# Sample attention: the value product with V as the stationary operand, written transposed, without the transposes back

## The diff under test

For a sample, the product with V is turned round: 128 channels of V are the stationary operand, and the 16 probability columns of the two heads that own these channels the moving one. Four such groups (`c`), each accumulated over four pages and the new rows, fill 64 columns of bank 7 with channels on partitions. ScalarE takes the own-head parts from there to `QKV` in two copies. The tile `RS`, the function `turn_back`, the second evacuation `sample_result`, and the semaphores `sb_done` and `sb_evac` with all their waits are gone; the norm's wait on `exp_done` is kept under a guard.

```diff
                 if i is None:
                     pe.wait_ge(pta_ready, na + 2)
                     pe.wait_ge(vr_in, 80 * (h + 1))
-                    for g in range(NPAGE + 1):
-                        kw = P if g < NPAGE else NQ
-                        mm = pe.matmul(PS[0:64, 7, :], PT[0:kw, u % 2, 64 * g:64 * g + 64], VR[0:kw, g, :], start=(g == 0), stop=(g == NPAGE))
+                    for c in range(HT):
+                        for g in range(NPAGE + 1):
+                            kw = P if g < NPAGE else NQ
+                            mm = pe.matmul(PS[:, 7, 16 * c:16 * c + 16], VR[0:kw, g, c * P:(c + 1) * P],
+                                           PT[0:kw, u % 2, 64 * g + 16 * c:64 * g + 16 * c + 16], start=(g == 0), stop=(g == NPAGE))
                     mm.then_inc(pv_done, 1)
                     return
-            def turn_back(s):
-
-                pe.wait_ge(att_evac, SMP[s] + 2)
-                pe.wait_ge(exp_done, WIDE[s] + 3)
-                for c in range(HT):
-                    mm = pe.transpose(PS[:, 2, 64 * c:64 * c + 64], RS[:, c * P:(c + 1) * P], IDN[0:64, 0:64])
-                mm.then_inc(sb_done, 1)
-
             def conv_norm(c, s_in, s_res, wide):
 
-                pe.wait_ge(exp_done, wide + 3)
-                pe.wait_ge(sb_evac, (wide + 2) // 10)
+                if wide >= 0:
+                    pe.wait_ge(exp_done, wide + 3)
                 norm_product(ONES_H, YSA, s_in, s_res, c, 2)
-                if n % 10 == 0 and n:
-                    turn_back(n // 10 - 1)
             def result(u, h, i, m, n, na, nb):
                 act.wait_ge(pv_done, u + 2)
                 if i is None:
-                    act.copy(RS[:], PS[0:64, 7, :]).then_inc(att_evac, 1)
+                    for h2 in range(2):
+                        src = PS[HD * h2:HD * (h2 + 1), 7, 0:64].rearrange("p (c x) -> p c x", x=16)[:, :, 8 * h2:8 * h2 + NQ]
+                        last = act.activation(QKV[HD * h2:HD * (h2 + 1), 0:HT, TP + h * NQ:TP + (h + 1) * NQ], src, ACT.Copy)
+                    last.then_inc(att_evac, 1)
-            def sample_result(s):
-                act.wait_ge(sb_done, s + 1)
-                for h2 in range(2):
-                    src = PS[HD * h2:HD * (h2 + 1), 2, 8 * h2:8 * h2 + 320].rearrange("p (c x) -> p c x", x=80)[:, :, 0:NQ]
-                    last = act.activation(QKV[HD * h2:HD * (h2 + 1), 0:HT, TP + s * NQ:TP + (s + 1) * NQ], src, ACT.Copy)
-                last.then_inc(sb_evac, 1)
-                if n % 10 == 0 and n:
-                    sample_result(n // 10 - 1)
```

More of the change, by code:

```diff
@@ L179, in build @@
         assert o <= A0 + 12 * T * 4
-        RS, o = at("RS", B0 + 10 * T * 4, [64, HALF])
         KS1, o = at("KS1", A0 + 12 * T * 4, [P, 2, TP], F32R)
@@ L275, in build @@
         ta_done, tb_done, pta_ready, ptb_ready = sem("ta_done"), sem("tb_done"), sem("pta_ready"), sem("ptb_ready")
-        pv_done, att_evac, sb_done, sb_evac = sem("pv_done"), sem("att_evac"), sem("sb_done"), sem("sb_evac")
+        pv_done, att_evac = sem("pv_done"), sem("att_evac")
         lfr_in, lfs_in, sel_in, cs_ready, cq_ready, sel_ready = (
@@ L477, in _ @@
             for k in range(KT):
-                if k == 6:
-                    sp.wait_ge(sb_evac, NS)
                 residual(k)
@@ L838, in scores @@
                     pe.wait_ge(la_copy, min(h // 2, NC))
-                if i == 8 and h:
-                    pe.wait_ge(sb_evac, h)
                 pe.wait_ge(exp_done, u + 1)
@@ L1288, in _ @@
             act.wait_ge(att_evac, 1 + NU)
-            act.wait_ge(sb_evac, NS)
             mix_high(2, QKV)
```

## The computation

```python
k_all = jnp.concatenate([k_past, k], axis=1)      # 512 + 8 keys of each sample
v_all = jnp.concatenate([v_past, v], axis=1)
c_all = jnp.cumsum(jnp.concatenate([lf_past, lf], axis=1), axis=1)
att = fox_attend(q, c_all[:, past:], pos_s_q, k_all, v_all, c_all, pos_s_k)

def fox_attend(q, c_q, pos_q, k, v, c_k, pos_k):
    s = jnp.einsum('bqhd,bkhd->bhqk', q, k) * (HEAD_DIM_B ** -0.5)
    bias = c_q - c_k                              # per head, query, key
    p = jax.nn.softmax(jnp.where(mask, s + bias, -jnp.inf), axis=-1)
    return jnp.einsum('bhqk,bkhd->bqhd', p, v)
```

## The kernel as it stood

| | before |
|---|---|
| median of 3 runs | 2767.14 us |
| the profiled execution | 2763.57 us, its span 2761.9 us |
| mean granted TensorE clock in it | 0.982 |
| TensorE matmul busy | 2639.9 us (96%), 15605 records |
| TensorE weight load busy | 2513.8 us (91%), 15605 records |
| VectorE / ScalarE / GpSimd busy | 49% / 27% / 15% |
| TensorE's share of the chain that ended last | 91% |

### One profiled run, no edit

The page is one execution under the profiler, slowest core; times in us unless marked ns, Lnnn a source line. Parts: engine busy times, 40 slices in busy tenths (PEclk is TensorE's granted clock), DMA queues, the critical chain, the costliest instruction groups (busy, mean ns, idle before and its releaser), DMA issues.

```text
span 2761.9 us, 38352 instructions
## 1 busy us (share of the span) xinstructions
PE 2639.9 (96%) x15605; PEld 2513.8 (91%) x15605; DVE 1341.3 (49%) x1990; ACT 732.3 (27%) x1250; POOL 412.8 (15%) x415
## 2 busy tenths in 40 slices
PE   8999699998899999999999999999999999999996
PEld 7999476668899999999999999988999999999995
DVE  4788654547763333333334644577433333333355
ACT  4110355544341111111111531225211111111114
POOL 3299122223200000000002200032000000000023
PEclk9999799999999999999999999999999999999998
DMA  7210411221021111111111131121111111111101
GB/s 230 50 31 31 134 55 62 69 81 63 16 62 39 46 40 46 47 46 47 36 41 46 51 100 46 36 102 39 46 47 47 42 36 46 47 39 39 47 16 65
DMA packets 165325, 152.55 MB, mean 55 GB/s; under 512 B 8609, under 2 KB 140049, under 8 KB 165144
## 3 DMA queue, kind: packets, MB, share of 16 engines
q1 hardware_dynamic: 157632, 133.92, 16.1%
q0 software_dynamic: 6208, 15.94, 1.8%
q10 hardware_dynamic: 1320, 0.24, 0.1%
HBM read 131.43 MB, written 18.93 MB: 54 GB/s over the span
## 4 chain that ended last, share of the span: by engine, by line
PE 91%; DVE 5%; issue 2%; ACT 1%; DMA 1%; SPq 0%; DVEq 0%; POOL 0%; ACTq 0%
PE PS L688 26%; PE PS L689 26%; PE PS L690 26%; PE PS L914 3%; PE PS L904 1%; PE PS L893 1%; PE PS L847 1%; PE PS L864 1%; PE PS L851 1%; DVE SPR L1610 1%; DVE AL L1504 1%; DVE RSD L1787 1%; PE PS L702 0%; PE PS L703 0%; PE PS L873 0%
## 5 line engine op out<-in xcount | busy, mean ns | idle before, releaser
L688 PE MATMUL PS<-AH,WHI 128*128 128x368 f32 x3360 | 1123.3, 334 | 34.4 <-DVE Y L1850 13.4
L689 PE MATMUL PS<-AL,WHI 128*128 128x368 f32 x3360 | 1116.2, 332 | 0.0
L690 PE MATMUL PS<-AH,WLO 128*128 128x368 f32 x3360 | 1112.4, 331 | 0.0
L688 PEld LDWEIGHTS PS<-AH,WHI 128*128 128x128 f32 x3360 | 636.2, 189 | 44.2 <-DVE Y L1850 16.0
L689 PEld LDWEIGHTS PS<-AL,WHI 128*128 128x128 f32 x3360 | 635.3, 189 | 3.0 <-issue 0.8
L690 PEld LDWEIGHTS PS<-AH,WLO 128*128 128x128 f32 x3360 | 635.7, 189 | 0.0
L1880 DVE TENSOR_TENSOR HF<-S,PS 128x368 f32<-128x368 f32 x132 | 70.9, 537 | 698.5 <-ACT S L1127 698.5
L688 PE MATMUL PS<-HH,WHI 128*128 128x368 f32 x1056 | 350.2, 332 | 3.3 <-DVE Y L1891 3.2
L689 PE MATMUL PS<-HL,WHI 128*128 128x368 f32 x1056 | 349.9, 331 | 0.0
L690 PE MATMUL PS<-HH,WLO 128*128 128x368 f32 x1056 | 349.6, 331 | 0.0
L1891 DVE TENSOR_TENSOR Y<-Y,PS 128x368 f32<-128x368 f32 x480 | 251.6, 536 | 156.5 <-PE PS L690 156.5
(11 more groups left out here) (255 smaller groups left out, 2295.0 us busy)
## 6 DMA issues: line engine op xcount, KB each, us to landing
RAW<-in_w_ffn_gate SPq DMA_DIRECT2D x44, 512.0 KB, 4.0
RAW<-in_w_ffn_up SPq DMA_DIRECT2D x44, 512.0 KB, 4.9
RAW<-in_w_ffn_down SPq DMA_DIRECT2D x44, 512.0 KB, 3.5
RAW<-in_w_in_even SPq DMA_DIRECT2D x20, 512.0 KB, 4.9
Y<-x_spill SPq DMA_DIRECT2D x16, 552.0 KB, 5.3
KR<-in_cache_k SPq DMA_DIRECT2D x32, 256.0 KB, 3.2
VR<-in_cache_v SPq DMA_DIRECT2D x32, 256.0 KB
RAW<-in_w_in_odd SPq DMA_DIRECT2D x16, 512.0 KB, 4.9
```

What stands on the lines that cost most here:

```text
L688: pe.matmul(out, wh, xh, start=first, stop=False)
L689: pe.matmul(out, wh, xl, start=False, stop=False)
L690: return pe.matmul(out, wl, xh, start=False, stop=last)
```

## Measured

The edit cost 0.86% of the run time.

The changed kernel takes 2789.91 us (median of 4 runs, 2787.41 to 2792.42) where the kernel before takes 2765.81 us (median of 4). The ratio is 1.0086, with a 95% interval of 1.0068 to 1.0103: slower by 24 us.

The account below looks back on a forecast made before the run. The prediction took TensorE to bound the kernel and summed 2767 - 5.5 (cheaper products) + 12 (clock falls) = 2773 us. It forecast 2772 us, with a range of 2758 to 2784 us.

Parts of the forecast that it names:

- TensorE bounds the stage, and its time reaches the end: Attention stage: TensorE, busy 96% of the span, carries the chain, so its time added or saved per sample reaches the end.
- Forty records at 0.107 us, the price of their weight load, make 4.3 us, so a sample saves 0.7 us: Sample's value product: forty records cost 4.3 us, replacing 4.97 us of old product and transposes back; about 0.7 us saved.
- The clock will fall in nearly every sample, as behind the first one before: Behind sample products: narrow 16-column streams lower the granted clock in seven more samples, at 1.7 us each, 12 us in all.
- -5.5 us for cheaper products: Value products of all eight samples: about 0.7 us saved in each, 5.5 us together.
- +12 us for the clock: Stretches behind the sample products: seven more clock falls, costing 12 us together.
- the strongest way to the other side: Sample products: back-to-back weight loads hold the clock at 1.00, saving 5.5 and 1.7 us in full, giving 2760 us.

## Afterwards

### Why the prediction missed: the clock was named, and its price was less than half

**The main cause.** The kernel became 24 us slower because TensorE's granted clock fell to its lower level (0.50, that is 1.2 GHz) in or behind every one of the eight sample products, where it had fallen behind one. Over the eight products and the 10 us behind each, 34.1 us of full-speed time were lost (9.2 us in the products, 24.9 us behind them), against 1.7 us by the one fall before, and the attention stage ended 28.5 us later. What makes the clock fall is that the twenty turned matmuls stream few columns behind each 128-column weight load. This was shown by changing only that: with 128 streamed columns in place of 16, and the same weight loads, the same number of records and copies of the same size, the clock fell once, for 1.7 us, and the kernel took 2768.6 us, against 2789.9 us with 16 columns. With 64 columns it took 2791.0 us, with 16 in the first half and 128 in the second 2789.2 us.

**"TensorE bounds the stage, and its time reaches the end" was right at full clock.** With the old product cut into four pieces and nothing else changed, each sample costs 0.93 us more. The start of the work behind the attention moved from 634.71 to 639.79 us, by 5.1 us. That is eight times 0.93, less the 1.7 us of one clock fall that this run did not have, less 0.7 us by which its first product began earlier. Of the time lost at low clock some 5 us did not reach the end of the stage, as the clock's part below shows.

**"Forty records at 0.107 us, the price of their weight load, make 4.3 us, so a sample saves 0.7 us" was wrong.** At full clock the new product took 5.07 us where 4.57 + 0.39 = 4.96 us went, 0.1 us more. The weight load was priced nearly right (0.11 us), but it is not all. Starts of successive weight loads in the trace, in us, from the last 128-row loads of one channel group into the next one:

```
                          128-row       to 8 rows   8-row   to 128 rows
turned, 16 columns        0.112 0.112   0.219       0.108   0.212
turned, 128 columns       0.111 0.112   0.312       0.109   0.305
old, cut in four pieces   0.109 0.109   0.308       0.055   0.303
```

Four pages have 128 rows each, the new tokens have 8, and going to the 8-row load and back costs about 0.1 us each way at 16 streamed columns and 0.2 at 128. The way back to 128 rows is also the start of the next channel group, and no run separates the two. The old product went to the short load once; the turned one does so in each of its four channel groups: 40 x 0.107 + 4 x 2 x 0.1 = 5.1 us, as measured. The old one took ten records at 0.43 us and 0.3 us beside them. So even with a perfect clock there was nothing to gain. The Trainium skill, "TensorE: Matmul & The Clock Gate", section "Step-by-step: what each phase is for", says that a weight load's time goes with its columns and not with its rows. The trace agrees for steady streams with few streamed columns: 0.053 us a record for 64 weight columns, 0.11 for 128, and 0.108 us between two 8-row loads of 128 columns. It adds the 0.1 to 0.2 us at each change between 128 and 8 rows.

**"The clock will fall in nearly every sample, as behind the first one before" was right in kind, and short in size.** The forecast took 1.7 us for each fall, from the one fall of the kernel before, and seven more of them, 12 us. The clock fell in all eight samples. This price is the step that failed most: in the fifth sample the clock stood at a mean of 0.66 over the 10.00 us behind the product, which is 3.4 us lost, twice the price used; in the second it stood at 0.66 in the product (7.20 us, 2.1 us above the undisturbed 5.07) and at 0.74 in the 10 us behind, 2.6 us more. The stage ended 28.5 us later: 0.6 us it had begun later, 0.8 us are the dearer products, and the remaining 27 us, or 3.4 us a sample, are put down to the clock. The lost full-speed time is larger, 34.1 - 1.7 = 32.4 us, so some 5 us of it did not reach the end of the stage; where they were absorbed was not traced. The forecast took for all samples the size of a single fall, one behind a product that streamed 512 columns. Behind and in the turned products the lower level lasted longer, about 6.8 us (0.34 x 10 / 0.5) to 10 us instead of 3.4 us, and the narrow records themselves ran slower where it reached them. Why these falls last longer than the one before, no run separates.

**The sum.** The forecast added -5.5 us for cheaper products and +12 us for the clock; over the stage they came out at +0.8 and +27 us. Both terms missed to the same side, and the measured 2790 us lies above the range of 2758 to 2784 us. The direction was right for the reason given; the strongest way to the other side, a clock held by back-to-back weight loads, did not happen.

The Trainium skill, "TensorE: Matmul & The Clock Gate", section "Part 1: The HAM clock gate", says that hardware sets the clock by how busy TensorE has lately been, and its table of states has the two levels seen here. The trace agrees on the levels (one-microsecond stretches stand at 1.00 or 0.50, or at the edge between them). But "busy" is not the busy time of a profile: TensorE counts as busy 5.07 of 5.07 us in the fifth product and 10.00 of 10.00 us behind it, and the clock fell all the same.

**What stays open.** The runs had 16, 64 and 128 streamed columns behind each weight load, in this one surrounding; where the border between 64 and 128 lies they do not say, nor whether it goes with the columns or with the share of time in which the array streams, nor how short a narrow stretch would leave the clock alone: the shortest tried, 2.43 us, did not. The small work behind a sample's product (transposes of 16 rows, a prompt block of 16 queries) is in all these kernels, also where the clock held, and may be needed for the fall; no run took it away. A turned product with the 8 new rows kept out of the channel groups was not tried.

### What to carry to other kernels

When a product is turned round to save streamed columns, price the weight loads it now waits for, the change to a short last load in each accumulation, and the clock: here a product of 5.07 us, in place of 4.96 us, cost 3.4 us more by the clock, most of it in work that had not been changed. A busy share of 100% did not tell whether the clock would hold. Read the granted clock in and behind the changed stretch: 24.9 of the 34.1 us lost lay behind the products. To test for it, widen the moving operand with columns nobody needs: if the kernel becomes faster with more work in it, it was the clock. Widen it enough: here 64 columns did not show it, 128 did.

### What the runs showed of the hardware that I had not expected

- More streamed columns made the kernel faster: 128 in place of 16 behind the same weight loads made each product 0.7 us longer (5.81 against 5.07 us) and the kernel 21 us shorter (2768.6 against 2789.9 us). 64 columns gave none of that time, although the clock was full in seven of their eight products: it fell behind each.
- 2.43 us of narrow records, followed by full-width ones, brought as much half-clock time as 5.07 us of them (mean clock 0.89 over the stage in both).
- Between weight loads of 128 and of 8 rows, the next load starts 0.1 us later than in a steady stream with 16 streamed columns and 0.2 us later with 128.
